# Modulation weights by feature columns in five parts, and the values of two heads in one product of 512 columns

## What was changed

The 16 pieces of the shift and scale weights are no longer loaded whole, one after the other, but by feature columns in five parts of 1, 1, 2, 2 and 2 blocks of 128 columns. Each part brings its columns of all 16 pieces (in two transfers, one for the shift and one for the scale), its blocks of x, and its rows of three weight tiles: values of head 0 and head 1, which are laid side by side, and the first U tile. The sums of part one are made by TensorE alone, those of the other four by VectorE in 16 operations of 128 or 256 columns, each waiting for the one before, and then by TensorE over the partitions. ScalarE makes the high parts of the part's weights and h_hi, GpSimd tmp and the low parts of the weights, VectorE h_lo. TensorE multiplies a feature block as soon as it is there: four blocks of positions x 512 columns of values (banks 0 to 3) and two U blocks (banks 4 and 5), and makes the next part's sums (banks 6 and 7) between the two. The values of heads 2 and 3 follow in the same form, in two tiles of four feature blocks. The 22 matmuls that ran ahead of the last sums are gone; three and four others stand in the opening. The later modulation pieces start at tile 4 instead of 2, with more tiles that take two.

The diff, cut to its core:

```diff
-DIRECT_PIECES = (1, 3)
+OPEN = ((0, 1), (1, 2), (2, 4), (4, 6), (6, 8))
+FIRST = 3
 GROUPS = ((0,), (1,), (2, 3, 4, 5), (6, 7, 8, 9), (10, 11))
 GROUP_OF = {u: g for g, units in enumerate(GROUPS) for u in units}
-REDUX_BEHIND = {17: GROUPS[2]}
+REDUX_BEHIND = {19: GROUPS[2]}
 PIECES_WITH = {}
 _n = 2 * SEC
-for _T in (*range(2, 37), *range(46, 53), *range(64, 70)):
-    _k = 2 if _T < 27 or _T == 31 or 34 <= _T <= 36 or _T in (65, 67, 69) else 1
+for _T in (*range(4, 37), *range(46, 53), *range(64, 70)):
+    _k = 2 if _T < 27 or 29 <= _T <= 36 or _T in (65, 67, 69) else 1
     PIECES_WITH[_T] = range(_n, _n + _k)
     _n += _k
...
-        T = begin()
-        chunk("V", T, h=h, c=0)
-        chunk("V", T, h=h, c=1)
-        if h == 0:
-            steps.append(dict(op="spatial_rows"))
-        else:
-            steps.append(dict(op="spatial", h=h - 1))
-        after_tile(T)
+    for T in range(FIRST):
+        st["T"] += 1
+    steps.append(dict(op="opening"))
+    first_values = [chunk("V", FIRST - 2, h=0, c=b) for b in range(NB)]
+    del steps[-NB:]
+    first_u = [chunk("U", FIRST - 1, n=n, sub=n) for n in range(2)]
+    del steps[-2:]
+    values = st["T"]
+    later_values = [chunk("V", values + 1, h=1, c=b) for b in range(NB)]
+    del steps[-NB:]
+    tile_done[values] = ("chunk", later_values[0]["C"] + 1)
+
+    def values_part(part, *blocks):
+        steps.append(dict(op="values", T=values + part, part=part, of=[later_values[b] for b in blocks]))
+
+    steps.extend(first_values[:2])
+    begin()
+    values_part(0, 0, 1)
+    steps.extend(first_values[2:])
+    values_part(0, 2, 3)
+    begin(late_ada=True, late_split=True)
+    values_part(1, 0)
+    steps.append(dict(op="spatial", h=0))
+    steps.extend(first_u)
+    steps.append(dict(op="late_split", T=values + 1))
+    values_part(1, 1)
+    steps.append(dict(op="spatial", h=1))
+    steps.extend(later_values[:2])
+    steps.append(dict(op="late_pieces", T=values + 1))
+    values_part(1, 2, 3)
+    steps.extend(later_values[2:])
     for kind in ("U", "Z", "ZB"):
-        for i in range(4):
+        for i in range(kind == "U", 4):
             T = begin()
             for sub in range(2):
                 d = chunk(kind, T, n=2 * i + sub, sub=sub, tmp=kind != "ZB", post=kind != "ZB",
                           cast=kind == "Z", val=kind == "Z")
-            if kind == "U" and i == 0:
-                steps.insert(len(steps) - 1, dict(op="spatial", h=GH - 1))
+            if kind == "U" and i == 1:
+                steps.append(dict(op="spatial", h=2))
+            elif kind == "U" and i == 2:
+                steps.insert(len(steps) - 1, dict(op="spatial", h=3))
...
+            def open_chunk(c):
+
+                k0, k1 = OPEN[c]
+                n = k1 - k0
+                for e in range(2):
+                    if c == 4 and e == 0:
+                        sp.wait_ge(first_full, 1)
+                    elif c == 4:
+                        sp.wait_ge(open_acc, 2)
+                    src = adat[SEC * e:SEC * e + SEC, :, P * k0:P * k1].rearrange("i p d -> p i d")
+                    sp.dma_start(ada_first[c][e][:], src).then_inc(ada_first_landed[2 * c + e], 16)
+                sp.dma_start(x[:, k0:k1, :], xt[:, k0:k1, :]).then_inc(x_landed[c], 16)
+                bf, at0 = k_slot(k0)
+                both = w_raw[bf][:, at0.start:at0.start + 512 * n].rearrange("p (k d) -> p k d", k=n)
+                for h in range(2):
+                    src = wt[h, :, HD * k0:HD * k1].rearrange("p (k d) -> p k d", k=n)
+                    sp.dma_start(both[:, :, HD * h:HD * h + HD], src).then_inc(open_landed[c], 16)
+                sp.dma_start(w_raw[wb[FIRST - 1]][:, HD * k0:HD * k1], wt[GH, :, HD * k0:HD * k1]).then_inc(open_landed[c], 16)
+
+            for c in range(len(OPEN)):
+                open_chunk(c)
+                if c == 0:
                     sp.dma_start(mats[:], matst).then_inc(const_in, 16)
-                    sp.dma_start(rmats_raw[:], rmatst).then_inc(rmats_in, 16)
-            for i in range(4):
-                sp.dma_start(x[:, 2 * i:2 * i + 2, :], xt[:, 2 * i:2 * i + 2, :]).then_inc(x_landed[i], 16)
-            sp.dma_start(w_raw[1][:], wt[1]).then_inc(w_landed[1], 16)
+
+            def load_values(part):
+
+                T = FIRST + part
+                sp.wait_ge(open_lo, 8 * (part + 1))
+                both = w_raw[wb[T]][:].rearrange("p (k d) -> p k d", k=4)
+                for h in range(2):
+                    src = wt[2 + h, :, D * part:D * part + D].rearrange("p (k d) -> p k d", k=4)
+                    sp.dma_start(both[:, :, HD * h:HD * h + HD], src).then_inc(w_landed[wb[T]], 16)
+
+            load_values(0)
             sp.dma_start(ws[:], wst).then_inc(layer0_in, 16)
             sp.dma_start(bs[:], bst).then_inc(layer0_in, 16)
+            sp.dma_start(rmats_raw[:], rmatst).then_inc(rmats_in, 16)
+            load_values(1)
...
@@ -975,7 +1056,7 @@
             def keep_busy(n):
 
                 for i in range(n):
-                    pe.matmul(bank[:, 3, :], upper, rmats[:].rearrange("p a b -> p (a b)"), start=True, stop=True)
+                    pe.matmul(bank[:, 7, 0:NCOL - 1], cols[:, 0:P], cols[:, 0:NCOL - 1], start=True, stop=True)
 
...
-            def chunk_pair(d):
-
-                T, C = d["T"], d["C"]
-                for c in range(2):
-                    wait_taken(pe, BEFORE_IN_BANK[C + c])
-                for k in range(DC):
-                    wait_h(layer[0], k)
-                    for c in range(2):
-                        dst = bank[:, (C + c) % 2, :]
-                        for i in range(2):
-                            blk = slice((2 * c + i) * P, (2 * c + i + 1) * P)
-                            w = slice(k * HD, (k + 1) * HD)
-                            ins = mm3(dst[:, i * HD:(i + 1) * HD], h_hi[:, k, blk], h_lo[:, k, blk],
-                                      w_hi[wb[T]][:, w], w_lo[wb[T]][:, w], i == 0 and k == 0, k == DC - 1)
-                        if k == DC - 1:
-                            ins.then_inc(chunk_full, 1)
+            def open_sums(c):
+
+                k0, k1 = OPEN[c]
+                n = k1 - k0
+                pe.wait_ge(const_in, 16)
+                for e in range(2):
+                    pe.wait_ge(open_acc, 2 * (c - 1) + e + 1)
+                    for j in range(n):
+                        at0 = 2 * P * e + P * j
+                        ins = pe.matmul(bank[:, 6 + c % 2, n * e + j:n * e + j + 1], acc[:, c % 2, at0:at0 + P],
+                                        ones[:, 0:1], start=True, stop=True)
+                ins.then_inc(first_full, 1)
+
+            def open_values(k):
+
+                bf, w = k_slot(k)
+                pe.wait_ge(h_lo_done, k + 1)
+                pe.wait_ge(open_lo, 2 * k + 1)
+                for b in range(NB):
+                    blk = slice(b * P, (b + 1) * P)
+                    ins = mm3(bank[:, b, :], h_hi[:, k, blk], h_lo[:, k, blk], w_hi[bf][:, w], w_lo[bf][:, w],
+                              k == 0, k == DC - 1)
+                    if k == DC - 1:
+                        ins.then_inc(chunk_full, 1)
+                if k == 3:
+                    ins.then_inc(early_used, 1)
+
+            def open_u(k):
+
+                bf = wb[FIRST - 1]
+                pe.wait_ge(open_lo, 2 * k + 2)
+                for n in range(2):
+                    a = k * HD + n * P
+                    ins = mm3(bank[:, 4 + n, :], w_hi[bf][:, a:a + P], w_lo[bf][:, a:a + P], h_hi[:, k, :],
+                              h_lo[:, k, :], k == 0, k == DC - 1)
+                    if k == DC - 1:
+                        ins.then_inc(chunk_full, 1)
+
+            def opening():
+
+                pe.wait_ge(cols_in, 16)
+                keep_busy(3)
+                pe.wait_ge(cond_done, 1)
+                for e in range(2):
+                    pe.wait_ge(ada_first_landed[e], 16)
+                    for i in range(SEC):
+                        ins = pe.matmul(bank[:, 6, e:e + 1], ada_first[0][e][:, i, :], cond[:, i:i + 1],
+                                        start=i == 0, stop=i == SEC - 1, skip_group_check=True)
+                ins.then_inc(first_full, 1)
+                keep_busy(4)
+                for c, (k0, k1) in enumerate(OPEN):
+                    for k in range(k0, k1):
+                        open_values(k)
+                        if k == k1 - 1 and c + 1 < len(OPEN):
+                            open_sums(c + 1)
+                        open_u(k)
+                        if k == DC - 2:
+                            pe.wait_ge(ws_done, 1)
+                            pe.matmul(bank[:, 7, :], ones, ws[:].rearrange("p h t -> p (h t)"), start=True,
+                                      stop=True).then_inc(rows_full, 1)
...
+            def values(d):
+
+                for v in d["of"]:
+                    C, bk = v["C"], CHUNK_BANK[v["C"]]
```

(214 more changed lines are left out.)

155 lines of the change are left out of this document (45 added, 110 removed).

## The program it belongs to

```python
def first_block(x, c, ...):
    cond = jax.nn.silu(c)
    for l in range(DEPTH):
        mod = cond @ ada_w[l] + ada_b[l]
        shift, scale, gate = jnp.split(mod, 3, axis=-1)
        h = x * (1.0 + scale[:, None, :]) + shift[:, None, :]
        y = even_mixer(h, ...) if l % 2 == 0 else mla_mixer(h, ...)
        x = layer_norm(DEEPNORM_ALPHA * x + (1.0 + gate[:, None, :]) * y, ln_g[l], ln_b[l])
    return x

def gmlp_spatial_unit(u, v, norm_g, norm_b, ws, bs):
    v = layer_norm(v.reshape(B, S, GMLP_HEADS, GMLP_HEAD_DIM), norm_g, norm_b)   # 4 heads of 256
    v = v.reshape(B, nb, GMLP_BLOCK, GMLP_HEADS, GMLP_HEAD_DIM)                  # 4 blocks of 128
    w = jnp.where(mask[None], ws, jnp.zeros_like(ws))
    sv = jnp.einsum('hts,bnshd->bnthd', w, v) + bs.T[:, :, None]
    return u * sv.reshape(B, S, GMLP_WIDTH)

def even_mixer(h, w_in, ...):
    proj = h @ w_in
    u, v, z_a, x_b, z_b = jnp.split(proj, [...], axis=-1)
    a = gmlp_spatial_unit(u, v, ...) * jax.nn.silu(z_a)
    ...
```

## Where the time went without the edit

| | before |
|---|---|
| time, median of three | 1319.28 us (1318.82 to 1855.0) |
| profiled execution, span | 1317.2 us |
| TensorE matmul busy | 1289.7 us, 98% |
| VectorE busy | 941.3 us, 71% |
| ScalarE busy | 580.2 us, 44% |
| GpSimd busy | 357.4 us, 27% |
| DMA, mean over the span | 118 GB/s |
| DMA in the first of 40 slices (32.9 us each) | 376 GB/s, 90% or more busy |

### Profiler output for the unedited kernel

The page is one execution under the profiler, slowest core; times in us unless marked ns, Lnnn a source line. Parts: engine busy times, 40 slices in busy tenths (PEclk is TensorE's granted clock), DMA queues, the critical chain, the costliest instruction groups (busy, mean ns, idle before and its releaser), DMA issues.

```text
span 1317.2 us, 18039 instructions
## 1 busy us (share of the span) xinstructions
PE 1289.7 (98%) x6874; PEld 1106.0 (84%) x6874; DVE 941.3 (71%) x1415; ACT 580.2 (44%) x889; POOL 357.4 (27%) x262
## 2 busy tenths in 40 slices
PE   5999999999999999999999999999999999999997
PEld 5998888778898888888888878888888988888887
DVE  7765654796777558888678888776785577776663
ACT  1422322321264347666422587653452477734441
POOL 1200210055620004655434221122115322221122
PEclk9999999999999999999999999999999999999999
DMA  9565666537725620111234311213533111212111
GB/s 376 171 199 180 187 201 193 158 117 204 234 79 153 174 87 21 41 52 51 88 122 142 112 65 64 96 53 110 154 97 115 65 64 65 95 55 75 64 64 64
DMA packets 35093, 155.18 MB, mean 118 GB/s; under 512 B 6848, under 2 KB 9024, under 8 KB 23744
## 3 DMA queue, kind: packets, MB, share of 16 engines
q1 hardware_dynamic: 35008, 154.04, 36.9%
HBM read 151.92 MB, written 2.10 MB: 117 GB/s over the span
## 4 chain that ended last, share of the span: by engine, by line
PE 88%; DVE 5%; issue 3%; ACT 1%; POOL 1%; DMA 1%; SPq 0%; DVEq 0%; POOLq 0%; ACTq 0%
PE bank L971 25%; PE bank L973 24%; PE bank L972 24%; PE bank L1334 2%; PE bank L1319 1%; PE bank L1338 1%; PE bank L1179 1%; DVE keep L2477 1%; PE bank L1510 1%; PE bank L1537 1%; PE bank L1535 1%; DMA ada_first<-adat 1%; PE bank L1307 1%; PE bank L1306 1%; PE bank L978 1%
## 5 line engine op out<-in xcount | busy, mean ns | idle before, releaser
L971 PE MATMUL bank<-h_lo,w_hi 128*128 128x512 f32 (+1 forms) x1064 | 407.1, 383 | 0.7 <-DVE k_both L2045 0.5
L973 PE MATMUL bank<-h_hi,w_hi 128*128 128x512 f32 (+1 forms) x1064 | 402.5, 378 | 0.0
L972 PE MATMUL bank<-h_hi,w_lo 128*128 128x512 f32 (+1 forms) x1064 | 402.2, 378 | 0.0
L1883 DVE TENSOR_TENSOR w_lo<-w_raw,w_hi 128x2048 fp32r<-128x2048 f32 (+2 forms) x91 | 207.1, 2275 | 75.6 <-ACT w_hi L1557 75.4
L971 PEld LDWEIGHTS bank<-h_lo,w_hi 128*128 128x128 f32 x1064 | 200.2, 188 | 37.6 <-issue 1.8
L973 PEld LDWEIGHTS bank<-h_hi,w_hi 128*128 128x128 f32 x1064 | 200.1, 188 | 37.7
L972 PEld LDWEIGHTS bank<-h_hi,w_lo 128*128 128x128 f32 x1064 | 200.3, 188 | 36.3 <-issue 0.2
L1557 ACT ACTIVATE w_hi<-w_raw 128x2048 fp32r<-128x2048 f32 (+2 forms) x91 | 166.7, 1832 | 89.7 <-PE bank L973 72.9
L1925 DVE SCALAR_TENSOR_TENSOR acc<-ada_raw,cond_four,acc 128x1024 f32<-128x1024 f32 x62 | 87.5, 1411 | 3.9 <-DMA ada_raw<-adat 1.0
L1685 ACT ACTIVATE tmp<-bank 128x512 f32<-128x512 f32 x48 | 28.8, 600 | 112.3 <-PE bank L973 111.1
L2477 DVE TENSOR_TENSOR_SCAN keep<-keep,rmats 128x127 f32<-128x127 f32 (+2 forms) x64 | 57.8, 942 | 1.0
(11 more groups left out here) (359 smaller groups left out, 2688.1 us busy)
## 6 DMA issues: line engine op xcount, KB each, us to landing
w_raw<-wt SPq DMA_DIRECT2D x83, 1024.0 KB, 5.5
ada_raw<-adat SPq DMA_DIRECT2D x256, 128.0 KB, 2.9
ada_first<-adat SPq DMA_DIRECT2D x16, 512.0 KB, 12.2
ada_raw<-adat SPq DMA_DIRECT2D x32, 256.0 KB, 5.7
w_raw<-wt SPq DMA_DIRECT2D x8, 640.0 KB, 3.9
spare_raw<-wt SPq DMA_DIRECT2D x3, 1024.0 KB, 5.1
x<-xt SPq DMA_DIRECT2D x4, 512.0 KB, 15.5
out<-outf SPq DMA_DIRECT2D x16, 128.0 KB, 1.8
```

What stands on the lines that cost most here:

```text
L971: pe.matmul(dst, ah, bl, start=start, stop=False, skip_group_check=True)
L972: pe.matmul(dst, al, bh, start=False, stop=False, skip_group_check=True)
L973: return pe.matmul(dst, ah, bh, start=False, stop=stop, skip_group_check=True)
L1883: dve.tensor_tensor(w_lo[wb[T]][:, 0:n], w_raw[wb[T]][:, 0:n], f(w_hi[wb[T]][:, 0:n]), ALU.subtract).then_inc(w_lo_done, 1)
```

## A guess before measuring

VectorE's narrow, linked sums were to bound the opening: from 12 us, 31 us of sums plus serial waits reach 57, then w_lo (1.7) and two blocks (8) about 66, against break-even at 69. Predicted 1317 us, range 1307 to 1325.

## On the chip

Change in run time: +0.55%.

The changed kernel takes 1327.08 us (median of four, 1326.56 to 1327.81) against 1319.05 us for the kernel before (median of four): a ratio of 1.0055 with a 95% interval of 1.004 to 1.007. One of the four executions of the kernel before was a slow one (1855.0 us), and the ratio goes by fast executions alone. The change makes the kernel 8 us slower. The profiled execution took 1326.56 us, with a span of 1324.7 us, 7.5 us more than the span before.

The account below looks back on a forecast made before the run.

Parts of the forecast that it names:

- What bounds the opening: Opening: VectorE sets its end, making the modulation sums in narrow, linked instructions, 31 us in all for the last four parts.
- The prices of narrow operations: VectorE's sums in the opening: 0.48 us for 256 columns and an estimated 0.34 for 128, against 1.28 for 1024.
- each of these four parts then waits serially for sum, columns, h and h_lo: Opening, parts two to five: after VectorE's sums each part waits about 3.1 us in series, plus 2.3 us of extra h_lo.
- The start: Beginning of the opening: the four later parts' chain starts near 12 us, so the last part's h is ready near 57.
- the extra h_lo: Opening, VectorE: additional h_lo work beyond the serial waits of the four later parts, put at 2.3 us.
- The last two blocks: End of the opening: TensorE's products of the last two feature blocks take 8 us, so it ends at about 66 us.
- The break-even: Opening's end: it must come by about 69 us, since 96 wide matmuls for heads 2 and 3 then cost 21 us.
- The strongest way to the other side: Opening: linked narrow operations cost more than their rows, TensorE falls to half clock in gaps; end near 78 us, kernel 1328 us.

## Review

### Why the prediction was wrong

Forecast were 1317 us, range 1307 to 1325; measured were 1327.1. The opening is the stretch up to the last product of the first eight feature blocks. The forecast said that it must end by 69 us to break even and would end near 66 us. It ended at 75.

**The main cause** is that VectorE's chain of sums sets the pace of the new opening, and that GpSimd's sixteen subtractions for the low parts of the weights hold this chain up for 9 us. With those subtractions left out, VectorE's operations of the same number and width took 9.0 us less, the last product of the opening started at 65.8 instead of 74.7 us, and the kernel took 1318.91 us instead of 1327.08. That is level with the kernel before (1319.02 us in the same comparison) and not 2 us faster, because of a second loss at about 420 us, told below.

- **What bounds the opening: right.** The forecast named VectorE. With half of the sums left out and all transfers kept, the kernel took 1314.41 us, 12.7 us less. In the changed kernel VectorE waited for no transfer between 10 and 80 us.
- **The prices of narrow operations: right.** Estimated were 0.34 us for 128 columns and 0.48 for 256; 352 and 485 ns were measured where GpSimd did not hold them up. A price of 1284 ns at 1024 columns means 218 ns that do not depend on the columns, paid 15 times before and 64 times now (the forecast's text said 128 instructions; its sum of 31 us went by 64), or 11 us more. The Trainium skill, "VectorE: DVE Perf Modes", section on the trn2 errata, says that small tiles pay such a fixed cost each time; these rows agree.
- **The failed step: "each of these four parts then waits serially for sum, columns, h and h_lo", with every VectorE operation at its duration from other stretches.** The forecast put GpSimd's subtractions behind the chain, as 1.7 us of their own at the end. They ran beside it and held it up, a term that the sum had at nothing and that measured 9.0 us. h_lo (the subtraction that makes the low part of h) took 1.66 us with a subtraction running on GpSimd and 0.69 without; a chain of seven sums 5.25 and 3.61. The Trainium skill, "SBUF — State Buffer", section "Who interferes with whom", states that a VectorE instruction with two SBUF inputs contends with a GpSimd instruction that reads SBUF, and that the order of issue decides which of them blocks. The traces agree: an h_lo that started 0.14 us behind GpSimd's subtraction was the one held up, and with the subtractions on VectorE a tmp on GpSimd that started 0.2 us behind one of them took 1.38 us instead of 0.77. The first operation of a sum, which reads one tile and a condition value, was held up too (0.81 us instead of 0.35). Before the change VectorE and GpSimd had met in the opening only over tmp and one mask.
- **The start: 3 us off.** The first part's h_lo was put at 12 us and ended at 15.5: 1.0 us by the hold-up; for the rest, VectorE waited 5.5 us for TensorE's direct sums of the first part, which took 7.0 us (32 matmuls of one column in the records). Without the hold-up other terms gave this back: the sums of parts two to five took 29.6 us instead of 31, and the extra h_lo 1.2 us instead of 2.3, since the last one stands behind the chain. So with the subtractions left out the last product started at 65.8 us, where 66 was forecast for the end: the sum was right but for the hold-up, in part because its errors cancelled.
- **The last two blocks: 1 us off**, 9.2 us instead of 8, since the matmul with ones for the spatial rows stands between them and the true distance of two starts is 0.228 us.
- **The break-even: right.** An end at 75.0 us gave a lag of 5.1 us, so break-even was near 70 us. The wider values are worth little: one product of 512 columns takes 0.228 us, two of 256 take 0.240, or 1.2 us over the 96.
- **The strongest way to the other side: wrong in its cause.** It had narrow operations cost more than their rows and TensorE at half clock. It gave 78 us and 1328 us, near the measured 75 and 1327.1, but by luck: where GpSimd did not hold them up the operations cost what their rows say. The clock did fall in the opening (0.50 from 24 to 28 us), but TensorE was waiting for VectorE in these stretches anyway.
- **Not priced at all: the second loss, 2.4 us here and more in other runs.** The opening takes VectorE and the buffers, so the later modulation pieces start at tile 4 instead of 2, and four of them move to tiles 29, 30, 32 and 33. There a weight tile is issued 33 us later, since it stands behind a piece that waits for its buffer, and TensorE waits 2.2 us for w_lo. With one piece again in each of these tiles (and a third in tiles 12 to 15) that wait was gone, but the queue was held up earlier and the kernel took 1336.96 us; with two pieces moved to tiles 27 and 28 it took 1327.13 us. No arrangement was found that avoids the loss, and none with the pieces back at tiles 2 and 3 was tried. The loss varies with the clock: with the subtractions left out the kernel was still 3.9 us ahead of the kernel before at 340 us and had lost all of it by 430 us, 2.0 us by the wait and 2.0 us behind it, most of it because the granted clock fell to the lower level for some 3 us. In the trace of the changed kernel the wait was as long and the clock stayed at 1.00; what decides this is not shown.

The sum of the changed kernel closes: 5.1 us in the opening and 2.4 us at 420 us are the 7.5 us between the spans. In the trace with the subtractions left out it is 3.9 us gained in the opening and 4.0 us lost again.

### What to carry to other kernels

Before work is put on GpSimd beside a busy VectorE, ask what both read: an "idle" engine can cost the critical one more than the work itself would. Here the same subtractions were cheaper on VectorE (1323.98 us, the last product of the opening at 70.2 us) than on GpSimd (1327.08 us, 74.7 us). Work cut into pieces so that it can start early pays its fixed cost per piece on the engine that sums it; reckon when the last piece is through, not when the first one is. And work that is displaced has to land somewhere: look at the queue and the stage that take it in. Here the loss in that second place was as large as the gain of the opening (4.0 and 3.9 us) even in the run in which nothing held VectorE's sums up.

### What the runs showed of the hardware

Even tmp, a GpSimd operation with one SBUF input, holds VectorE up: with the subtractions left out, h_lo still took 1.18 us in two of the parts, beside a running tmp. GpSimd is held up in turn: tmp of 128x512 took 0.77 us with VectorE idle beside it in the changed kernel, 1.13 in the kernel before, where h_lo ran beside it, and 1.35 on average with the sixteen subtractions on VectorE, all else being the same.

The granted clock followed TensorE's gaps in the opening. Windows of the changed kernel:

```profile
20.00:22.00 2.00, 0.15 (x2) 0.16 (x2) 1.65 (x5) 0.00 (x0) 0.00 (x0) 1.00 1.05 381
22.00:24.00 2.00, 2.00 (x8) 1.35 (x8) 0.75 (x3) 0.82 (x1) 1.40 (x2) 0.73 1.08 362
24.00:26.00 2.00, 1.10 (x3) 0.70 (x3) 1.97 (x3) 0.92 (x1) 1.73 (x2) 0.50 1.09 351
26.00:28.00 2.00, 2.00 (x6) 1.52 (x6) 1.86 (x4) 0.66 (x2) 0.00 (x0) 0.50 1.11 349
```

After a stretch almost without matmuls it fell to 0.50, the lower level (1.2 GHz). What it cost on the path is small: the partition sums at 33.5 us took 1.02 us, where the same four behind a like wait took 0.61 at full clock (48.0 us), and VectorE waited 1.1 us for them instead of 0.7. At 416 us, behind the 2.0 us wait for w_lo, it cost more, because there TensorE had no slack: with the subtractions left out, matmuls of 512 columns started every 0.43 us instead of 0.23 for some 3 us.
